# Six gate products of the first tile moved into the last attention pass, four of them kept as raw float32; w_out loaded in two halves

### What is the reference?

```python
u = rms_norm(x)
conv_a, conv_gate, q, k, v, gate_logits = split(u @ w_in)   # 1024, 1024, 3 x 1536, 2 x 1024
conv_out = silu(layer_norm(depthwise_conv31(conv_a * sigmoid(conv_gate)))) @ w_conv_out
attn = dilated_window_attention(q, k, v)     # 3 groups of 8 heads, merged by their denominators
gates = sigmoid(gate_logits + b_gate)        # gate A and gate B, 1024 each
merged = gates_A * conv_out + gates_B * (attn @ w_attn_out)
h = x + merged @ w_out
h = h + conv_ffn(rms_norm(h))                # up, depthwise_conv3, SwiGLU, down
y = rms_norm(h)
```

### What does the change do?

Six of the eight gate B products of tile 0 are made in the last five double steps of the last pass and behind it, in the two banks that the projections used. Four results are copied by DVE as float32 to SBUF, where ACT reads them later; two stay in their banks. w_gB is loaded in four column quarters instead of two row halves. w_out's first half is loaded where all of it was, its second half into the room of the last pass's values, when the last value product is done. Several buffers get other addresses, and the attention-out products other banks.

```diff
-            wo = at_kb("wo", 40, [128, 8, 1024], BF16)
+            wo = [at_kb("wo0", 40, [128, 4, 1024], BF16), at_kb("wo1", 24, [128, 4, 1024], BF16)]
+            NRAW = 4
+            raw = [at_kb("raw%d" % i, 48 + 2 * i, [128, 512], F32) for i in range(NRAW)]
+            t_gb, v_raw = sem("gateB_ready"), sem("gateB_raw_kept")
+            GB_ = (0, 1)
@@ s3_pool
                         e.wait_ge(t_pv, NU * (NSEQ - 1))
-                        for q in range(2):
-                            e.dma_start(out=wgBt[:, 4 * q:4 * q + 4], in_=w_gB_d[:, 4 * q:4 * q + 4]).then_inc(d_wgB, 16)
+                        for q in range(4):
+                            e.dma_start(out=wgBt[:, :, 256 * q:256 * q + 256], in_=w_gB_d[:, :, 256 * q:256 * q + 256]
+                                        ).then_inc(d_wgB[q], 16)
...
-                        for q in range(2):
-                            e.dma_start(out=wo[:, 4 * q:4 * q + 4], in_=w_o_d[:, 4 * q:4 * q + 4]).then_inc(d_wo, 16)
+                        e.dma_start(out=wo[0][:], in_=w_o_d[:, 0:4]).then_inc(d_wo, 16)
...
+                e.wait_ge(t_pv, NG)
+                e.dma_start(out=wo[1][:], in_=w_o_d[:, 4:8]).then_inc(d_wo, 16)
@@ s3_pe
+                def gate_ahead(dc):
+                    if dc % 2 == 0:
+                        e.wait_ge(d_wgB[dc // 2], 16)
+                    if dc == 0:
+                        e.wait_ge(a_q, 8 * NSEQ)
+                        e.wait_ge(v_k, 8 * NSEQ)
+                    if dc >= 2:
+                        e.wait_ge(v_raw, dc - 1)
+                    mm_chain(e, bank(GB_[dc % 2]), [(wgBt[:, kc, dc * 128:(dc + 1) * 128], uT[:, kc, 0:512])
+                                                    for kc in range(8)]).then_inc(t_gb, 1)
...
+                    if s_ >= NST_ - 5:
+                        gate_ahead(s_ - NST_ + 5)
                     if s_ >= 1:
                         back(2 * s_ - 1)
@@ s3_dve
                     if s_ >= 1:
                         sums(2 * s_ - 1)
+                    if NST_ - 5 <= s_ < NST_ - 5 + NRAW:
+                        dc = s_ - NST_ + 5
+                        e.wait_ge(t_gb, dc + 1)
+                        e.tensor_copy(out=raw[dc][:], in_=bank(GB_[dc % 2])).then_inc(v_raw, 1)
@@ merge stage
-            gb = [at_kb("gb%d" % i, 24 + 2 * i, [128, 512], F32) for i in range(2)]
-            tm = [at_kb("tm%d" % i, 28 + 2 * i, [128, 512], F32) for i in range(2)]
+            gb = [at_kb("gb%d" % i, 72.5 + 2 * i, [128, 512], F32) for i in range(2)]
+            tm = [at_kb("tm%d" % i, 32 + 2 * i, [128, 512], F32) for i in range(2)]
-            junk = at_kb("junk3", 32, [128, D], BF16)
-            xs = [at_kb("xs3%d" % i, 34 + 2 * i, [128, D], BF16) for i in range(2)]
+            junk = at_kb("junk3", 125.5, [128, D], BF16)
+            xs = [at_kb("xs30", 127.5, [128, D], BF16), at_kb("xs31", 36, [128, D], BF16)]
-            AO_, GB_, H_ = (0, 1), (2, 3), 4
+            AO_, H_ = (2, 3), 4
@@ s4_pe
+                    if n >= 6:
+                        if n in (6, 7):
+                            e.wait_ge(d_wgB[3], 16)
+                        e.wait_ge(a_gb, n - 1)
+                        mm_chain(e, bank(GB_[k]), [(wgBt[:, kc, dsl], uT[:, kc, tsl]) for kc in range(8)]).then_inc(t_gb, 1)
                     if n == 0:
-                        e.wait_ge(d_wgB, 32)
-                    if n == 0:
                         e.wait_ge(a_exp, NG)
-                    if n >= 2:
-                        e.wait_ge(a_gb, n - 1)
-                    mm_chain(e, bank(GB_[k]), [(wgBt[:, kc, dsl], uT[:, kc, tsl]) for kc in range(8)]).then_inc(t_gb, 1)
@@ s4_act
-                    e.wait_ge(t_gb, n + 1)
+                    if n < NRAW:
+                        e.wait_ge(v_raw, n + 1)
+                    else:
+                        e.wait_ge(t_gb, n + 1)
+                    if n == 0:
+                        e.wait_ge(v_p, NG)
                     if n >= 2:
                         e.wait_ge(v_tm, n - 1)
-                    e.activation(out=gb[k][:], in_=bank(GB_[k]), func=AF.Sigmoid, bias=vcol(V_BGB + dc)).then_inc(a_gb, 1)
+                    e.activation(out=gb[k][:], in_=raw[n][:] if n < NRAW else bank(GB_[k]), func=AF.Sigmoid, bias=vcol(V_BGB + dc)).then_inc(a_gb, 1)
```

More of the change, by code:

```diff
@@ L766, in build @@
             wgBt = at_kb("wgBt", 8, [128, 8, 1024], BF16)
-            wo = at_kb("wo", 40, [128, 8, 1024], BF16)
+            wo = [at_kb("wo0", 40, [128, 4, 1024], BF16), at_kb("wo1", 24, [128, 4, 1024], BF16)]
[3 more added lines that the diff above has]
+            GB_ = (0, 1)
             wao = at_kb("wao", 0, [128, 4, 1024], BF16)
-            d_wgB, d_wao, d_wo = sem("wgB_landed"), sem("wao_landed"), sem("wo_landed")
+            d_wgB = [sem("wgB_landed%d" % i) for i in range(4)]
+            d_wao, d_wo = sem("wao_landed"), sem("wo_landed")
             d_vb = [sem("vb_landed%d" % i) for i in range(2)]
@@ L1154, in build @@
             d_h = [sem("h_stored%d" % i) for i in range(2)]
-            t_gb, t_ao, t_h, t_tr3 = sem("gateB_ready"), sem("attn_out_ready"), sem("h_ready"), sem("r2_transposed")
+            t_ao, t_h, t_tr3 = sem("attn_out_ready"), sem("h_ready"), sem("r2_transposed")
             a_gb, a_sq3 = sem("gateB_done"), sem("r2_square_done")
@@ L1283, in out_piece @@
                         ins = mm_chain(e, bank(h_bank(i) + half),
-                                       [(mg[b][:, kc, j * 128:(j + 1) * 128], wo[:, kc, half * 512:(half + 1) * 512])
+                                       [(mg[b][:, kc, j * 128:(j + 1) * 128], wo[kc // 4][:, kc % 4, half * 512:(half + 1) * 512])
                                         for kc in range(8)])
```

### What does the profiler show before the change?

One profiled execution on the slowest core, in us unless ns is written; L12 is line 12 of the kernel. 1 busy time (PEld: TensorE's weight loads), 2 busy tenths in 40 slices (PEclk: granted clock), 3 DMA queues, 4 the chain that ended last, 5 costly groups with the idle time before them and its releaser, 6 DMA issues.

```text
span 2546.6 us, 39476 instructions; the slowest of 8 cores (2538.3 to 2546.6 us)
## 1 busy us (share of the span) xinstructions
PE 2414.5 (95%) x12678; PEld 1143.1 (45%) x12678; DVE 1379.6 (54%) x2099; ACT 1049.6 (41%) x1647; POOL 701.0 (28%) x726
## 2 busy tenths in 40 slices
PE   6999999799999989898999998999999999999998
PEld 3544445344444545454444444444444444444443
DVE  4541111467734666666734445777777777732222
ACT  2212333355543565656642222555555555521111
POOL 4422344322202030303143332334333333300000
PEclk9999999999999999999999999999999999999999
DMA  8743663412212212121356544133322122264652
GB/s 200 197 119 91 141 144 97 120 63 67 67 38 54 51 42 51 42 51 42 76 147 178 163 139 127 38 80 76 74 67 59 50 67 54 72 189 152 194 193 99
DMA packets 180375, 252.82 MB, mean 99 GB/s; under 512 B 57040, under 2 KB 137040, under 8 KB 175952
## 3 DMA queue, kind: packets, MB, share of 16 engines
q1 hardware_dynamic: 161936, 208.35, 27.0%
q0 software_dynamic: 18240, 41.95, 10.2%
HBM read 196.79 MB, written 95.42 MB: 115 GB/s over the span
## 4 chain that ended last, share of the span: by engine, by line
PE 45%; ACT 8%; issue 7%; DVE 6%; POOL 2%; ACTq 0%; DVEq 0%; POOLq 0%
PE ps L37 40%; ACT cv L1494 4%; PE ps L960 3%; DVE cv L1501 3%; DVE ca L1501 2%; ACT ca L1482 2%; POOL ab L1422 2%; PE ps L943 1%; POOL at L872 1%; PE ps L127 1%; ACT c0v L1494 0%; PE ps L938 0%; ACT rl L1019 0%; ACT pT L1037 0%; DVE c0a L1501 0%
## 5 line engine op out<-in xcount | busy, mean ns | idle before, releaser
L37 PE MATMUL ps<-t_uT,wuv 128*128 128x512 bf16 x1408 | 332.3, 379 | 20.7 <-DVE cv L1501 9.0
L37 PE MATMUL ps<-t_uT,wua 128*128 128x512 bf16 x1408 | 332.6, 379 | 0.7 <-DVE hT L1310 0.7
L1422 POOL TENSOR_TENSOR ab<-sa,cv 128x512 bf16<-128x512 f32 x154 | 195.8, 1271 | 407.1 <-DVE cv L1501 360.8
L37 PE MATMUL ps<-wd,actt 128*128 128x512 bf16 x1280 | 288.4, 381 | 3.3 <-DVE ca L1501 3.3
L1501 DVE SCALAR_TENSOR_TENSOR cv<-ps,t_vecs,cv 128x512 f32<-128x512 f32 (+1 forms) x352 | 218.2, 661 | 125.4 <-ACT cv L1494 125.4
L37 PEld LDWEIGHTS ps<-t_uT,wuv 128*128 128x128 bf16 x1408 | 129.8, 97 | 210.2 <-issue 71.0
L1459 ACT ACTIVATE sa<-ca 128x512 f32<-128x512 f32 x154 | 97.1, 630 | 291.6 <-DVE ca L1501 169.5
L1501 DVE SCALAR_TENSOR_TENSOR ca<-ps,t_vecs,ca 128x512 f32<-128x512 f32 (+1 forms) x352 | 217.0, 658 | 0.3 <-ACT ca L1482 0.3
L37 PEld LDWEIGHTS ps<-t_uT,wua 128*128 128x128 bf16 x1408 | 137.4, 98 | 166.8 <-issue 5.8
L37 PEld LDWEIGHTS ps<-wd,actt 128*128 128x128 bf16 x1280 | 125.6, 98 | 155.8 <-issue 6.0
L37 PE MATMUL ps<-t_wv,t_uT 128*128 128x512 bf16 x768 | 178.1, 388 | 15.0 <-DVE t_vt L629 8.9
(11 more groups left out here) (152 smaller groups left out, 3575.5 us busy)
## 6 DMA issues: line engine op xcount, KB each, us to landing
act_scr<-ab SPq DMA_DIRECT2D x20, 1024.0 KB, 4.4
t_xt<-x SPq DMA_DIRECT2D x32, 512.0 KB, 6.0
xt<-x SPq DMA_DIRECT2D x32, 512.0 KB, 4.7
h_scr<-hT SPq DMA_DIRECT2D x32, 512.0 KB, 5.2
ht<-h_scr SPq DMA_DIRECT2D x32, 512.0 KB, 3.7
out<-ot SPq DMA_DIRECT2D x32, 512.0 KB, 2.6
v_scr<-t_vt SPq DMA_DIRECT2D x96, 128.0 KB
vb<-v_scr SPq DMA_DIRECT2D x12, 1024.0 KB, 6.8
```

The source lines that it names most:

```text
L37: ins = e.matmul(out, lhsT=l, rhs=m, start=(i == 0), stop=(i == n - 1))
L1422: e.tensor_tensor(out=ab[b][:, tt * 512:(tt + 1) * 512], in0=sa[k % 2][:], in1=buf(n, cv, c0v)[:], op=ALU.mult).then_inc(p_ab, 1)
```

### What were the times without the change?

| | before |
|---|---|
| median of 3 runs | 2550.07 us |
| profiled execution, its own time | 2548.16 us |
| span of its slowest core | 2546.6 us |
| TensorE (PE) busy | 2414.5 us, 95% |
| DVE busy | 1379.6 us, 54% |
| ACT busy | 1049.6 us, 41% |
| POOL busy | 701.0 us, 28% |

### Did it help?

About level: a run takes 0.19% more time than it did.

The changed kernel takes 2554.12 us (median), the kernel before in the same rounds 2548.49 us. The ratio is 1.0019, 95% interval 1.0012 to 1.0027: slower by 0.19%, some 5 us. Medians here count every execution, also those in a slower state that some executions of either kernel fall into; over the fast executions alone they are 2552.1 and 2547.0 us, and every ratio in this document is of fast executions. The forecast was 2546.8 us, faster by 0.13%.

The account below looks back on a forecast made before the run. TensorE was taken to lead from the first tile's gate products to w_out, with idle time in the last attention pass. 3.8 us off less 0.5 us back gave 3.3 us off: 2546.8 us, between 2541.5 and 2552.

Parts of the forecast that it names:

- In the pass they fit: Last attention pass: two to three gate chains per 10 us, adding 3.5 to 5.2 us, fit beside TensorE's 5.81 us busy.
- The saving: First tile's gate stretch: six chains worth 10.4 us leave it, but the first w_out product comes only 3.8 us earlier.
- The chains and copies: Last pass: DVE's four extra copies, about 0.65 us each, fill its free 1.5 us in 10 and may cost 0.5 us.
- The way to the other side: Strongest case against a gain: slow gate chains delay the pass and w_out's second half lands late; kernel takes 2554 us.
- chains at half clock: Last pass: gate chains at 3.18 us each delay its score and value products.
- the late half of w_out: Issued about 1291.7, expected near 1302, in time; in the adverse case it lands after TensorE wants it.
- everything behind moves up rigidly: After the first w_out product, the whole 3.3 us gain carries through, as TensorE is full there.

### Why the forecast of faster was wrong

The main cause: the first of the six gate chains comes up in TensorE's stream 4.9 us after its weights are asked for, and on the late core of every pair (cores 0-1, 2-3, 4-5, 6-7; late is the one that reaches the last pass later) the first quarter of w_gB took 9.8 to 12.9 us to land. TensorE works through its stream in order, so the rest of the last attention pass stood behind that chain, 8.27 us on core 3, the slowest. With that quarter loaded a pass earlier, into other room, and all else kept, the wait was gone, the stretch from the pass's first score product to the first w_out product fell from up to 62.9 us to 53.5 to 55.7 us, and the kernel took 2546.3 us (0.9993 times the kernel before in the same rounds) where the changed kernel had taken 2554.1 (1.0019 times). With the wait made longer (w_gB in row halves, up to 12.6 us) it took 2556.1 us (1.0034 times).

The step that failed: "In the pass they fit". It counted TensorE's time alone, 3.5 to 5.2 us of chains against the idle time in 10 us, and that part was right. It left the operand out and so put the wait for it at nothing; it measured 5.2 to 8.3 us on the late cores. The load can't go to its place before the last pass has begun, since values of the pass before it lie there, and the profile before had the prices: on core 0 the two halves were issued at 1257.3 and 1257.8 and landed 9.8 and 15.5 us after their issues, while TensorE ran through the two and a half double steps up to the place of the first chain in about 5 us. Half of 9.8 us, for half the bytes, would have left no slack, and the whole of it a wait of 5 us: either would have made this wait a rival with a price. What no row before showed is that on the late cores a column quarter, with half the bytes of a row half, would land no sooner: 9.8 to 12.9 us after its issue against 9.8 to 10.3. The form of the load has a large part in it: with w_gB stored by quarters, so that a quarter is read in pieces of 8 KB in place of 1 KB, the same bytes landed in 6.6 to 7.4 us there, and the kernel took 2548.0 us (0.9998 times the kernel before).

The rest, point by point.

The saving: the forecast had 3.8 us off the stretch and 0.5 us back. With no wait the stretch is 53.6 us against 57.6: 4.0 us off, nearly as forecast. Of the six chains, each worth 1.73 us, only four leave a part of the stream that binds. Before, the first multiply of the merge (DVE's, gate by attention-out product) came 36.8 us after the start of the stretch (1290.56 on core 0) and the first w_out product 20.8 us behind it. With the first quarter early they were 36.9 and 16.7 us (core 0 of that kernel: multiply at 1283.16, w_out at 1299.87). The first two chains used to run while TensorE would have waited for the sigmoid anyway. Now TensorE idles 6.7 us there (7.0 in the changed kernel) and comes back at the lower clock, where three matmuls take 1.44 us that take 0.81 at full clock. So the 6.9 us of the four chains shrink to 4.0: TensorE starts 0.8 us behind the multiply, and its first four attention-out products take 5.5 us instead of 3.4.

The chains and copies: the pass was forecast to stretch by 0.5 us through DVE's four copies. They took 0.68 us each, and the first multiply moved from 36.8 to 36.9 us: hardly anything. At the end of the pass POOL's normalisation sets the pace, two operations every 3.5 us with the copies as without them.

The way to the other side: the prediction saw it in chains at half clock and in the late half of w_out. On core 3 only the first chain was slow, and as a consequence of the wait (3.57 us, after 8 us without work; the second took 1.89). The second half of w_out was not waited for in any of the traces read here: the first w_out product followed the attention-out product before it without idle time, at 1313.84 on core 3, 7 us after that half had landed (issued at 1297.0, landed 9.8 us later). A small wait of that kind came on some late cores instead: the attention tile of the second merge tile, loaded at the same time as that half, was waited for 1.05 us on core 0 of the changed kernel and up to 1.95 us with the first quarter early. The price of the other side, 2554 us, came close to the 2554.1 measured by luck: the mechanism was another.

The cores: the forecast was made from core 0 alone. The metric takes the slowest core, and waits for loads differ between the two cores of a pair, so that a gain of 3.6 us on core 1 was worth nothing beside a loss of 5.3 us on core 3. The Trainium skill, page HBM Reference, section Specifications (TRN2), states that the two cores of a pair share the bandwidth of their HBM domain. The traces fit this: in every pair the late core, whose pass begins 5 to 9 us behind by each core's own time, saw the longer landing (9.8 to 12.9 us against 6.1 to 7.3), also with contiguous quarters (6.6 to 7.4 against 5.0 to 5.1). That the neighbour's loads, issued 5 to 9 us earlier if the cores' spans began together, are the reason was argued and not tried alone.

Behind the stretch: from the first w_out product to the end the kernel before took 1235.1 to 1235.5 us on all cores; the changed one took 1234.1 to 1236.9 and the one with the early quarter 1234.0 to 1238.4 us. Of this 0.35 us lie in the merge, the rest in the feed-forward stage, which the change doesn't touch, and the granted clock tells the cores apart. Between 880 and 960 us behind the first w_out product it was 0.98 on every core before. In the changed kernel it was 1.00 on the four cores that took 1234.1 to 1234.8 us, 0.98 on core 1 (1235.8) and 0.96 on the three that took 1236.7 to 1236.9. One window of core 3 and one of core 2, from the changed kernel (start and end, length, busy times with counts of PE, PEld, DVE, ACT and POOL, granted clock, DMA share, GB/s):

```profile
2230.00:2240.00 10.00, 6.25 (x20) 2.22 (x20) 7.18 (x12) 5.23 (x8) 3.57 (x3) 0.74 0.64 194
```

```profile
2220.00:2230.00 10.00, 7.69 (x36) 3.56 (x37) 8.09 (x15) 3.94 (x7) 3.81 (x3) 1.00 1.01 334
```

On both cores TensorE waits 3.3 us for the same DVE result about there (until 2235.8 on core 3, until 2222.3 on core 2); on core 3 the clock falls, on core 2 it stays. What decides between the two was not tried. With it the totals of the profiled executions add up: the slowest core of the changed kernel took 4.1 us longer than that of before (5.3 us more in the stretch, 1.6 more behind it, 2.8 less ahead of it, where the kernels are the same), and with the early quarter 2.5 us less (3.0 less in the stretch, 3.1 more behind it, 2.6 less ahead of it). So the forecast that everything behind moves up rigidly didn't hold to the microsecond either, and 4.0 us off the stretch became only 1.8 us in the median beside the kernel before (2546.3 against 2548.1 us), with an interval that still includes no gain.

### What carries over to other kernels?

Before work is moved into an engine's idle time, ask when its operands can be there: take issue and landing of the load from the profile on the slowest core, and the moment at which the engine will come for them. On an in-order stream a filler that waits stops everything behind it, so that it needs a load issued a stage earlier or a place later in the stream. When a load is cut so that its first part may be used early, cut it so that a part is one long run in memory, and look at the late core of a pair. And a few microseconds saved in one stage can be given back where the clock falls in a later one.

### What did the runs show of the hardware?

A load issued by POOL that casts float32 to bf16, 512 KB as written to the chip, was slower in pieces of 1 KB read and 512 B written than in pieces of 8 KB read and 4 KB written, with the same bytes: issue 0.88 us against 0.54, landing 6.1 to 7.3 us against 5.0 to 5.1 on early cores and 9.8 to 12.9 against 6.6 to 7.4 on late ones. The Trainium skill, page DMA: Bandwidth & Descriptors, section Specifications, gives 512 B as the least transfer for line rate. The small pieces here are not below it, and the runs still show a cost; here the measurement decides.

A wait of 3.3 us for one DVE result, at the same place of the program, left TensorE's granted clock at 1.00 on some cores and let it fall on others (1.00, 0.98 or 0.96 over 80 us around it), and the cores differed by up to 2.8 us behind the first w_out product in the changed kernel.
